# Routing takes over the first gather and the first weights' split, and the first norm is reordered, in a mixture-of-experts layer

**Profile.** How to read it: one execution, slowest core, us unless ns; L and a number is a source line. 1 busy time by engine, 2 the same in 40 slices (tenths; PEclk the granted TensorE clock), 3 DMA queues, 4 the chain that set the end, 5 groups by cost and what they waited for, 6 DMA issues and landing times. The chain is left out here.

```text
span 1741.5 us, 34218 instructions
## 1 busy us (share of the span) xinstructions
PE 1549.5 (89%) x15131; PEld 1309.8 (75%) x15131; DVE 875.5 (50%) x1384; ACT 565.9 (32%) x862; POOL 226.7 (13%) x203
## 2 busy tenths in 40 slices
PE   5899999838999897999879996699999999999995
PEld 2899999826777725888744554699988999988995
DVE  2711451156666414555423336656566665566662
ACT  2611221054555501222221101333344443344440
POOL 0100000001110004765100000111111111111101
PEclk7999999968999899999999996699999999999998
DMA  9210114351110241000043235457776677777662
GB/s 346 88 49 1 49 49 37 17 108 15 23 23 1 99 146 33 6 4 3 3 180 102 80 126 205 170 182 216 231 232 228 211 234 212 237 225 234 206 194 37
DMA packets 120994, 210.88 MB, mean 121 GB/s; under 512 B 39631, under 2 KB 51063, under 8 KB 120719
## 3 DMA queue, kind: packets, MB, share of 16 engines
q1 hardware_dynamic: 107679, 175.03, 31.5%
q0 software_dynamic: 9216, 33.56, 8.0%
q10 hardware_dynamic: 3952, 0.10, 0.2%
HBM read 180.73 MB, written 28.92 MB: 120 GB/s over the span
## 5 line engine op out<-in xcount | busy, mean ns | idle before, releaser
L2438 PE MATMUL psum<-hgT_high,unit_high 128*128 128x256 f32 x1024 | 290.5, 284 | 2.0 <-ACT hgT_high L2353 2.0
L2439 PE MATMUL psum<-hgT_low,unit_high 128*128 128x256 f32 x1024 | 290.4, 284 | 0.0
L2440 PE MATMUL psum<-hgT_high,unit_low 128*128 128x256 f32 x1024 | 290.3, 284 | 0.0
L2347 ACT CAST unit_high<-arena 128x2048 fp32r<-128x2048 f32 x96 | 178.8, 1929 | 141.7 <-DMA arena<-in_w_down 59.8
L2386 DVE TENSOR_TENSOR unit_low<-arena,unit_high 128x2048 fp32r<-128x2048 f32 x96 | 214.3, 2285 | 18.4 <-ACT unit_high L2347 18.4
L2438 PEld LDWEIGHTS psum<-hgT_high,unit_high 128*128 128x128 f32 x1024 | 197.2, 193 | 3.0 <-ACT hgT_high L2353 2.4
L2439 PEld LDWEIGHTS psum<-hgT_low,unit_high 128*128 128x128 f32 x1024 | 197.2, 193 | 0.6
L2440 PEld LDWEIGHTS psum<-hgT_high,unit_low 128*128 128x128 f32 x1024 | 197.2, 193 | 0.0
L638 PE MATMUL psum<-w_high,hT_high 128*128 128x256 f32 (+3 forms) x504 | 143.0, 284 | 5.9 <-DVE hT_low L557 5.8
L638 PE MATMUL psum<-w_high,hT_low 128*128 128x256 f32 (+3 forms) x504 | 142.6, 283 | 0.0
L638 PE MATMUL psum<-w_low,hT_high 128*128 128x256 f32 (+3 forms) x504 | 142.4, 283 | 0.0
(11 more groups left out here) (313 smaller groups left out, 2867.2 us busy)
## 6 DMA issues: line engine op xcount, KB each, us to landing
arena<-in_w_gate SPq DMA_DIRECT2D x32, 1024.0 KB, 10.6
arena<-in_w_up SPq DMA_DIRECT2D x32, 1024.0 KB, 6.5
arena<-in_w_down SPq DMA_DIRECT2D x32, 1024.0 KB, 8.3
arena<-in_w_ada SPq DMA_DIRECT2D x8, 2048.0 KB, 8.3
arena<-in_w_ada SPq DMA_DIRECT2D x8, 1024.0 KB, 13.2
arena<-in_x_sample SPq DMA_DIRECT2D x16, 512.0 KB, 11.8
w_whole<-in_w_in SPq DMA_DIRECT2D x8, 1024.0 KB, 5.9
out_y<-arena SPq DMA_DIRECT2D x10, 512.0 KB, 5.1
```

The lines of the kernel that those rows point to most:

```text
L2347: nc.scalar.copy(s.unit_high[j % UNIT_H], s.unit_x[j % UNIT_X]).then_inc(high_done, 1)
L2438: nc.tensor.matmul(out, w[0], x[0], start=first, stop=False)
L2439: nc.tensor.matmul(out, w[0], x[1], start=False, stop=False)
L2440: return nc.tensor.matmul(out, w[1], x[0], start=False, stop=last)
```

**Starting point.**

| what | value |
|---|---|
| time, median of 3 (lowest to highest) | 1742.31 us (1742.11 to 1743.95) |
| profiled execution: time, span | 1743.27 us, 1741.5 us |
| TensorE busy | 1549.5 us, 89% |
| VectorE, ScalarE, GpSimd busy | 50%, 32%, 13% |
| first operation on the router's scores (VectorE) | 1071.36 us |
| memset and 14 operations for tiles over capacity | 1083.43 to 1086.44 us |
| `in_col`, then the two `id_col` products | from 1090.90; from 1091.96, 1.22 us busy |
| `in_row`, two halves | from 1093.33, 2.63 us busy |
| first two splits of the experts' stage, ScalarE / VectorE | from 1111.87, 3.70 us / from 1113.80, 4.49 us |
| GpSimd's part of the first weights' low half | from 35.04, 3.57 us |

**Computes.**

```python
h = _rms_norm(x, norm1) * (1 + sc1) + sh1
mix = _mixers(h, ...)                  # begins with h @ w_in
x = x + g1 * mix
h = _rms_norm(x, norm2) * (1 + sc2) + sh2
scores = sigmoid(h @ w_router)         # 16 experts in 4 groups
sel = scores + b_router                # best group, then its top 2
w_sel = w_sel / sum(w_sel)
hid = silu(h @ w_gate[e]) * (h @ w_up[e])
x = x + g2 * sum_e(gates[e] * (hid @ w_down[e]))
```

**Modification.** In routing, GpSimd computes the two `id_col` products and issues the first expert's gather; ScalarE and VectorE split the first two weight units (`AHEAD = 2`); the tiles over capacity are counted by one broadcast comparison and one reduction. The router's bias is loaded, and Sigmoid's table called up, at the end of the stage before. In the first norm, ScalarE squares tiles 0 to 4, 6 and 8 and VectorE 5 and 7; tile 1 is loaded ahead of the first weights, which arrive in two halves; tile 2 is scaled and transposed behind tile 0's product. `hg_rows` lies at another address.

```diff
 # stage_front
             for t in range(NT):
-                if t == 1:
-                    load_projection(sp, s, d, 0)
+                if t == 2:
+                    for h in range(2):
+                        sp.dma_start(s.w_whole[0][:, HALF[h]], w_zba[:, HALF[h]]).then_inc(w0_in[h], 16)
...
-            pool.wait_ge(high_done, 1)
+            pool.wait_ge(w0_high, 2)
...
-            square(0)
-            deviate(0)
-            split(0)
-            deviate(1)
-            square(2)
+            for t in range(2):
+                square(t)
+                deviate(t)
+            for h in range(2):
+                act.wait_ge(w0_in[h], 16)
+                nc.scalar.copy(s.w_high[0][:, HALF[h]], s.w_whole[0][:, HALF[h]]).then_inc(w0_high, 1)
...
+                if t == 0:
+                    square(2)
+                    deviate(2)
+                if t + 3 < NT and t + 3 not in SQUARES_DVE:
                     square(t + 3)
 # VectorE
-                if n == NB - 1:
-                    scale_rows(0)
                 nc.vector.tensor_copy(s.mod_part[n % 2], s.bank[n % 2]).then_inc(partial_out, 1)
-            split(0)
+                if n >= NB - 2:
+                    scale_rows(n - NB + 2)
...
-            square(1)
-            scale_rows(1)
+            dve.wait_ge(w0_high, 1)
+            nc.vector.tensor_tensor(s.w_low[0][:, HALF[0]], s.w_whole[0][:, HALF[0]], s.w_high[0][:, HALF[0]].bitcast(F32),
+                                    ALU.subtract).then_inc(low_done, 1)
 # TensorE
                 unit(t)
+                if t == 0:
+                    turn(2)
 # stage_output
+            sp.dma_start(s.b_router, d["b_router"]...).then_inc(router_bias_in, 16)
+            nc.scalar.activation(s.warm, s.epsc, ACT.Sigmoid)
 # stage_route
+        @block.gpsimd
+        def _(pool):
+            pool.wait_ge(cols_found, 1)
+            for which in range(2):
+                part = slice(which * NT, (which + 1) * NT)
+                nc.gpsimd.tensor_tensor(s.id_col[:, part], s.in_col[:, part], s.token..., ALU.mult).then_inc(ids_ready, 1)
+            pool.wait_ge(index_ready, 1)
+            for i in range(2):
+                nc.gpsimd.indirect_dma_start(out=s.hg_rows[:, i, :], ..., in_=d["h2_rows"], ...).then_inc(s.first_rows, 16)
 # ScalarE
+            for j in range(AHEAD):
+                act.wait_ge(s.unit_in[j], 16)
+                nc.scalar.copy(s.unit_high[j], s.unit_x[j]).then_inc(first_high, 1)
 # TensorE
-            pe.wait_ge(cols_ready, 1)
...
+                    if out is s.bank[4]:
+                        pe.wait_ge(ids_ready, i // NT + 1)
+                        pe.wait_ge(rows_ready, i // NT + 1)
 # VectorE
-            link(nc.vector.memset(R["over"], 0.0))
-            for k in range((N_TOK - CAP + P - 1) // P):
-                link(nc.vector.tensor_scalar(R["o16"], R["total"], CAP + k * P + 0.5, None, ALU.is_gt))
-                tt(R["over"], R["over"], R["o16"], ALU.add)
+            link(nc.vector.tensor_scalar(R["o16"], R["total"], CAP + 0.5, 1.0 / P, ALU.subtract, ALU.mult))
+            tt(tiles_over, R["o16"]..., s.count..., ALU.is_gt)
+            link(nc.vector.tensor_reduce(R["over"], tiles_over, AX.X, ALU.add))
...
+            first_low(0)
             dve.wait_ge(listed, 1)
...
+            nc.vector.tensor_copy(s.slot_idx, s.slot_num).then_inc(index_ready, 1)
...
+            first_low(1)
             dve.wait_ge(listed, 2)
 # stage_experts
-            gather(0)
             gather(1)
...
-            split(0)
-            split(1)
             turned_out(0)
```

More of the change, by code:

```diff
@@ L48 @@
 UNITS = 6
+AHEAD = 2
 UNIT_X, UNIT_H = 7, 6
@@ L295, in views @@
     s.unit_high = [parts(f"unit_high{i}", 17408 + 2048 * i, 2048) for i in range(UNIT_H)]
-    s.hg_rows = view(29696, 2, D)
+    s.hg_rows = view(49960, 2, D)
     s.hgT_high = parts("hgT_high", 31744, KD, CAP)
@@ L324, in stage_front @@
     high_done, low_done, low_pool = sem("w_high"), sem("w_low"), sem("w_low_pool")
+    w0_in, w0_high = [sem(f"w0_in{h}") for h in range(2)], sem("w0_high")
+    HALF = [slice(h * KD // 2, (h + 1) * KD // 2) for h in range(2)]
+    SQUARES_DVE = (5, 7)
     taps_in, conv_chain, conv_done, conv_silu = sem("taps_in"), sem("conv_chain"), sem("conv_done"), sem("conv_silu")
@@ L354, in split_after, with count_squares @@
         return (last_of[g - 1] + last_of[g - 2] if g > 1 else last_of[0]) // 4 * 2
+    def count_squares(t):
+        on_dve = sum(x < t for x in SQUARES_DVE)
+        return t - on_dve, on_dve
     def conv_row(i):
@@ L376, in _ @@
                 for h in range(2):
-                    ks = slice(h * KD // 2, (h + 1) * KD // 2)
-                    sp.dma_start(s.ada_ring[n][:, ks], w_ada[:, ks, n * 512:(n + 1) * 512]).then_inc(ada_in[n][h], 16)
+                    sp.dma_start(s.ada_ring[n][:, HALF[h]], w_ada[:, HALF[h], n * 512:(n + 1) * 512]).then_inc(ada_in[n][h], 16)
             for t in range(NT):
-                if t == 1:
-                    load_projection(sp, s, d, 0)
+                if t == 2:
+                    w_zba = d["w_in"][0].rearrange("(k p) n -> p k n", p=P)[:, :, COL_Z:COL_Z + GROUPS[0][1]]
+                    for h in range(2):
+                        sp.dma_start(s.w_whole[0][:, HALF[h]], w_zba[:, HALF[h]]).then_inc(w0_in[h], 16)
                 src = d["x_prompt"][0] if t == 0 else d["x_sample"][0, (t - 1) * P:t * P, :]
@@ L401, in _ @@
         def _(pool):
-            pool.wait_ge(high_done, 1)
-            nc.gpsimd.tensor_tensor(s.w_low[0][:, KD // 2:], s.w_whole[0][:, KD // 2:], s.w_high[0][:, KD // 2:].bitcast(F32),
+            pool.wait_ge(w0_high, 2)
+            nc.gpsimd.tensor_tensor(s.w_low[0][:, HALF[1]], s.w_whole[0][:, HALF[1]], s.w_high[0][:, HALF[1]].bitcast(F32),
                                     ALU.subtract).then_inc(low_pool, 1)
@@ L407, in _ @@
                 nc.gpsimd.memset(s.qkv_fm[:, :, at:at + n], 0.0).then_inc(padded, 1)
-            pool.wait_ge(high_done, 2)
+            pool.wait_ge(high_done, 1)
             nc.gpsimd.tensor_tensor(s.w_low[1], s.w_whole[1], s.w_high[1].bitcast(F32), ALU.subtract).then_inc(low_pool, 1)
@@ L429, in square @@
                 act.wait_ge(s.x_in[t], 16)
-                if t >= 2:
-                    act.wait_ge(squared[0], t // 2)
+                if t >= 1:
+                    act.wait_ge(squared[0], count_squares(t)[0])
                 nc.scalar.activation(s.junk1, s.x_all[:, t, :], ACT.Square, accum_out=s.ss[:, t:t + 1]).then_inc(squared[0], 1)
             def deviate(t):
-                act.wait_ge(squared[t % 2], t // 2 + 1)
+                who = 1 if t in SQUARES_DVE else 0
+                act.wait_ge(squared[who], count_squares(t)[who] + 1)
                 nc.scalar.activation(s.rstd[:, t:t + 1], s.ss[:, t:t + 1], ACT.Sqrt, bias=s.epsc, scale=1.0 / D).then_inc(std_done, 1)
@@ L457, in _ @@
             nc.scalar.activation(s.warm, s.epsc, ACT.Sqrt)
-            square(0)
-            deviate(0)
-            split(0)
-            deviate(1)
-            square(2)
+            for t in range(2):
[4 more added lines that the diff above has]
+                nc.scalar.copy(s.w_high[0][:, HALF[h]], s.w_whole[0][:, HALF[h]]).then_inc(w0_high, 1)
             for t in range(NT):
-                if t + 2 < NT:
+                if t >= 1 and t + 2 < NT:
                     deviate(t + 2)
@@ L476, in _ @@
                 nc.scalar.copy(tile_of_third(s.hT_high, t), tile_of_third(s.hT_whole, t)).then_inc(n_high, 1)
-                if t + 3 < NT and (t + 3) % 2 == 0:
+                if t == 0:
+                    square(2)
+                    deviate(2)
+                if t + 3 < NT and t + 3 not in SQUARES_DVE:
                     square(t + 3)
@@ L498, in split @@
             def split(g):
-                dve.wait_ge(high_done, g + 1)
-                ks = slice(0, KD // 2 if g == 0 else KD)
-                nc.vector.tensor_tensor(s.w_low[g][:, ks], s.w_whole[g][:, ks], s.w_high[g][:, ks].bitcast(F32), ALU.subtract).then_inc(low_done, 1)
+                dve.wait_ge(high_done, g)
+                nc.vector.tensor_tensor(s.w_low[g], s.w_whole[g], s.w_high[g].bitcast(F32), ALU.subtract).then_inc(low_done, 1)
             def evict(i):
@@ L510, in square @@
                 dve.wait_ge(s.x_in[t], 16)
-                if t >= 3:
-                    dve.wait_ge(squared[1], t // 2)
+                if count_squares(t)[1] >= 1:
+                    dve.wait_ge(squared[1], count_squares(t)[1])
                 nc.vector.scalar_tensor_tensor(s.junk1_dve, s.x_all[:, t, :], 1.0, s.x_all[:, t, :], ALU.mult, ALU.mult,
@@ L558, in _ @@
                                         tile_of_third(s.hT_high, t).bitcast(F32), ALU.subtract).then_inc(n_low, 1)
-                if t + 3 < NT and (t + 3) % 2 == 1:
+                if t == 0:
+                    scale_rows(2)
+                if t + 3 in SQUARES_DVE:
                     square(t + 3)
@@ L1851, in stage_output @@
```

(51 more changed lines are left out.)

**Forecast.** The prediction took TensorE, busy for 89% of the span, to bound the kernel. From 1742.3 us it took 9.5 for routing to the experts and 4 for the first norm, giving 1728.8 us, range 1724 to 1734.

**Outcome.** New time over old: 0.9901, so faster.

The changed kernel takes 1725.93 us (median of 4, 1724.70 to 1726.46) against 1742.82 us on the same chip, a ratio of 0.9901 with a 95% interval of 0.9884 to 0.9919: 16.9 us less. The profiled execution took 1726.17 us, with a span of 1724.4 us against 1741.5 us. One later run of the kernel before, at 1845.81 us and a granted clock of 0.818, was slow; it counts in its median of 1744.39 us, but in no ratio.

What follows compares the result with a forecast made beforehand.

Steps and rivals of the forecast that it cites:

- routing's term of 9.5 us: Passage from routing to the experts: first transposes start near 1110 instead of 1120.01, 9.5 us less.
- The gather's wait goes under the list: Routing: first gather starts when the list's first half is ready, about 1101, instead of in the next stage at 1112.62.
- The same 7.4 us for the gather: Routing: the gather moved up still takes 7.4 us and lands near 1108.4, with something allowed for queues shared with weight loads.
- The splits of the first two weight units go under the list products: Routing: the split, 3.7 us on ScalarE and 4.5 on VectorE, goes under the list products.
- The list comes forward by at most about 2.3 us: Routing: g2 products end at 1092.6, list products start at 1094.83; list and stage's end come at most about 2.3 us sooner.
- VectorE's chain shortens by nearly 6 us: Routing: tile count (about 3.0 us, replaced by some 0.8), id columns (1.2) and earlier bias and table loads (about 2.4).
- First norm, 4 us: First norm: GpSimd's weight piece ends near 40, first product starts near 41.4 instead of 45.42, 4 us less.
- Gather and products held up, and a slower kernel: Routing: VectorE and weight loads delay GpSimd's gather and two products, the front gains nothing, 1746 us; chance of slower 0.03.

**Why the prediction was right, and where a term was mis-sized.**

The main cause of the gain is that the first expert's rows reach TensorE 13.6 us sooner after the start of routing (37.89 instead of 51.45 us). The gather is issued 8.83 us sooner behind the list's first half, because it no longer waits for the next stage; the list (of tokens by slot) starts 2.70 us sooner, and its first half runs at the higher clock, which brings 3.78 us; the gather itself loses 1.75. The reordered first norm adds about 4. With only routing changed the kernel took 1731.96 us against 1744.47, and with only the front changed 1740.64 (11.9 and 4.2 us by the ratios). The forecast of 1728.8 us, 13.5 less than before, had the direction, both places and the range (1724 to 1734) right; the measured time is 1725.93, 16.9 less, because routing's term of 9.5 us was too small: it measures 13.56 in the trace, and 13.44 in that of the kernel with only routing changed.

- **The gather's wait goes under the list: right.** The gather was to start when the first half of the list is ready instead of in the next stage. It does: GpSimd issues it 1.03 us after VectorE's first read of the list, instead of 9.86. With the gather alone put back, the kernel took 1733.12 us (0.9935 of before instead of 0.9901), and TensorE again waited 9.30 us for the rows.
- **The same 7.4 us for the gather: too short, but allowed for.** It takes 9.14 us to the first transposes, beside 1.41 MB of weight loads; issued in the next stage, beside 0.01 MB, it took 6.90. The forecast allowed "something" for queues that the two share: a landing at 1108.4 but first transposes at 1120.0 - 9.5 = 1110.5, so about 2 us; the loss was 1.75. The profile lists gather and loads under different queues, on the same 16 DMA engines.
- **The splits of the first two weight units go under the list products: right.** ScalarE's start at 1086.33, VectorE's at 1091.09 and 1097.62. The first ends on VectorE at 1093.37, just as the list's first half is done; in the run with the chain partly undone the same split held up VectorE's read by over a microsecond.
- **The list comes forward by at most about 2.3 us: right for its start, wrong for its end.** This is the step that failed. The start moved by 2.70 us, since TensorE's g2 products (for the factor on the experts' sum) still stand ahead of it. But the list's durations were carried over from the rows of before, where it ran at a granted clock of 0.50 (1.2 GHz) after a wait of 2.2 us. Right behind the g2 products it starts at 1.00 (2.4 GHz), and its first half is read after 4.15 us instead of 7.93. That is the 3.78 us missing from the term. Two runs show it from both sides: with VectorE's chain in the changed kernel as long as before, TensorE waits 1.78 us and the list takes 15.16 us instead of 10.00 (kernel 1731.28 us); with three more products put into the wait of the kernel before, its list takes 11.70 us instead of 15.56, and that kernel becomes 3.7 us faster by the ratio (1740.46 against 1744.39).
- **VectorE's chain shortens by nearly 6 us: 4.5 in fact.** The two `in_row` products, which make the 0/1 matrix that the list needs last, end 22.86 us after the stage's start instead of 27.40. The id columns moved to GpSimd saved nothing there: VectorE's two `in_row` products, which now run beside GpSimd's, take 4.04 us instead of 2.63, about what the two id column products had cost (1.37 with the gap between). With these put back on VectorE, the old count of the tiles over capacity too, and only the early bias and table kept, the kernel took 1728.61 us, not to be told from the change; its routing took 0.4 us more.
- **First norm, 4 us: right, by luck, by two errors of opposite sign.** The first product came at 40.02, not at 41.4. It was to wait for GpSimd's piece of the weights, ending near 40; that ended at 38.54, and the product waited for VectorE's low half of the first tile, which ended at 39.88. The forecast had seen the tile's square go from VectorE, but not that two 128x8 operations there, 2.23 us beside GpSimd's piece before, would take 0.24 ahead of it. At the tile that starts at 59.59 before and 55.03 after, 4.56 of the 5.40 us are left: the first products run at the lower clock for longer (0.61 granted in the first 5 us after, 0.82 before). In full runs the front alone brings 4.2 us, and on top of the new routing 5.4.
- **Gather and products held up, and a slower kernel: did not come.** Both hold-ups exist (1.4 us on VectorE, 1.75 us at the gather), but they are smaller than the waits that went.

The Trainium skill's page "SBUF — State Buffer", section "Who interferes with whom", says that a VectorE instruction with two SBUF inputs contends with a GpSimd instruction that reads SBUF, and that the port pair they share is an exclusive lock. The trace agrees: `in_row` has two such inputs, and its halves take 2.09 and 2.03 us beside GpSimd's two products (0.89 and 2.00) against 1.36 each alone. The four end in turns, at 1085.37 (GpSimd), 1086.58, 1087.33 (GpSimd) and 1088.54.

What drops the clock is not fully settled. The wait is not all of it: in the changed kernel the clock falls from 1.00 to 0.50 inside an unbroken run of list products, between 1093.3 and 1096.0. What the runs bear out is that a list which starts sooner after TensorE's last products ahead of it has more of itself at 2.4 GHz: with no wait it took 10.00, 10.67 and 10.96 us, with 0.98 and 1.05 us of wait 11.70 and 12.33, with 1.75 and 1.78 us 15.04 and 15.16, and with 2.23 us 15.56. The Trainium skill's page "TensorE: Matmul & The Clock Gate", section "What's actually happening", has the gate follow how busy TensorE was shortly before, between two states of 1.2 and 2.4 GHz. The windows at 0.50 and 1.00 agree with the two states. The fall inside the list does not follow from the busy time that the trace shows: from 1089.2 on, TensorE is busy for 2.00 of 2.00, 2.10 of 2.10 and 2.70 of 2.70 us.

**What to carry to other kernels.**

Before carrying over a duration of TensorE's products, look at the granted clock of the window in which it was read: when a change removes the wait ahead of them, the same products may take half as long (here 20 in 2.0 us instead of 15 in 3.2). A transfer that needs only part of a result is best issued as soon as that part is there, at the price of the traffic it then meets. When several cuts shorten one chain, find which of them the consumer still feels. Here putting the tile count and the id columns back cost 0.4 us of routing, and the bias load and the table on top of them 4.7; work handed to GpSimd came back as contention (1.41 us for the 1.37 saved). Work moved ahead of a read on the same engine delays the read when the data is there first (over a microsecond in one run).

**What the runs showed of the hardware that was not expected.**

- Extra products made a kernel faster: three fillers of 0.9 us each in TensorE's wait of 2.23 us cut the following list from 15.56 to 11.70 us.
- A wait of the same length has different outcomes. Ahead of one tile of the projection TensorE waits 3.00 us in both profiles; before, the granted clock afterwards is 1.00, after, it is 0.52, and the first products there take 0.56 and 0.43 us instead of 0.39 and 0.29. In four other executions with the changed front, behind 2.99 or 3.00 us, it took 0.39 us in three and 0.59 in one.
- The second half of an indirect gather's issue on GpSimd took 2.83 us while VectorE split weights at the same time, in all three profiled kernels that have the two side by side, and 0.95 us in the changed kernel's routing, beside other work of VectorE.
